# A hybrid S5 and attention step: local recurrence and half of the powers moved to VectorE

## The chip, the cores and the metric

One Trainium2 chip, all 8 cores, one launch. The time is device microseconds of the slowest core. Each core computes 64 prompt tokens of 512 and one of 8 sample sequences (4 tokens), that is 68 of its own; for the state and the keys and values it also reads the prompt up to its own tokens, a window of 516 columns.

## What is computed

```
z = rms_norm(x) @ w_in                       # u, q, k, v, f, two gates
u -> S5 branch: abar, bbar from a, dt, b; h[t] = abar*h[t-1] + bbar*u[t]   (complex, 64 groups x 64 states)
     y = Re(c h) + d*u; gelu; y * sigmoid(y @ w_glu + b_glu)
q, k, v, f -> attention with forgetting: softmax(q k / sqrt(128) + c_q - c_k) v, past keys by pages
x2 = x + (sigmoid(g1)*(y_ssm @ w_br_ssm) + sigmoid(g2)*(y_att @ w_br_att)) @ w_out
y  = x2 + (silu(xn2 @ w_gate) * (xn2 @ w_up)) @ w_down
```

All of it is float32. The 64 x 64 states of the S5 branch stand on 128 partitions in 32 tiles (STILES), real and imaginary part apart.

## The kernel before

**Weights and splits.** All weights pass as units of 128 x 1024 (512 KB). SP loads a unit into a raw slot (`load`), ScalarE writes its rounded hi part (`hi_to`, L393), VectorE the rest, lo = raw - hi, in place (`lo_to`, L401; the text calls this the split). TensorE multiplies hi by x_hi and x_lo, then, as the last third, lo by x_hi (`window_product` L425, or `product` L411 to L415). A slot is free when TensorE has used its unit. Before unit U_LATE there are 8 raw and 4 hi slots, from there to the gates 4 and 2 (the others become `hs` and `xo_hi`), from U_GATE on 10 and 4. `ahead[n]` is the last unit whose hi slot is free once unit n is used. ScalarE and VectorE make this split first in each step, so a step m of theirs starts behind TensorE's product m.

**Window steps.** The 48 window steps m (N_WIN tiles i of 128 outputs, two units each: m = 2i + s) give u (tiles 0 to 7), k (8 to 15) and v (16 to 23) for all 516 columns. From step Q_FROM on Q_EACH units of q follow in a step, behind the window's unit. Each engine has the 48 steps as one loop, and all other work of the phase is hung into steps by constants: TURN_STEP, BU_STEP, MIX_STEP and so on. The order of each engine is that loop's order, so a wait in a step holds all later steps of that engine. Per step VectorE has the split, on odd steps the tile's copy from PSUM (`window_tile`), and further `q_normed`, copies of u_nat and v_nat, for k the root's inverse (L1780).

**The state before the own tokens** comes from powers of abar: GpSimd builds them in 8 groups of 4 tiles (L662 to L684, 7 doublings of four operations each, two buffers `pw`), TensorE turns two tiles a step from TURN_STEP on (`turn_powers`) and sums u in 4 blocks (`sum_blocks`), ScalarE copies, VectorE multiplies by B and reduces (`times_b`, s_wp).

**The own tokens.** From BU_STEP on TensorE computes B u (`bu`), VectorE scales it into `hs` (`scale_bu`, s_hin). The 64 own tokens are 8 blocks of 8. GpSimd runs the recurrence inside all blocks at once, j = 1 to 7 (L719 to L736, in two halves of 16 tiles), then the four sample tokens (`advance`), the sum over the 4 past blocks, and the chain over the 8 own blocks (L773 to L777), which gives `h_in`, the state before each block; then s_hcar. VectorE waits for it at MIX_STEP and adds abar^(j+1) h_in to all tokens, one j a step (`add_blocks_of_states`, L1716 to L1722), then s_scan. The gate units' third and fourth hi slots and the cache pages wait for s_scan.

**Behind the window** 64 gate units, 8 + 16 + 16 + 32 + 176 + 88 units of the other weights and 32 cache pages follow. SP loads in the order of units.

Of the kernel before, what the change touches and what calls it, by code (L numbers as in the profile page):

```python
# [53 lines left out]
Q_FROM, Q_EACH = 1, 2  # L54


def u_win(m):

    return m + Q_EACH * min(max(m - Q_FROM, 0), UD)
# [18 lines left out]
HS_STEP = 28  # L78
# [6 lines left out]
TURN_STEP = 10  # L85
Q_TURN_STEP = 9
LATER_TILE = 13
B_STEP, C_STEP = 26, 32
BU_STEP = 29
SCAN = 8  # L90
Z_COL = 300
MIX_STEP = 39
# [49 lines left out]
def build(nc, a):  # L142
# [107 lines left out]
    h_part = at("h_part", [P, 2, 2, STILES // 2, SCAN], F32, o_v1)  # L250
# [235 lines left out]
    s_hcar = sem("states_in_blocks")  # L486
# [14 lines left out]
    s_pw, s_ptr, s_pn = sem("powers_ready"), sem("powers_turned"), sem("powers_nat_ready")  # L501
# [37 lines left out]
    with nc.Block() as block:  # L539

        @block.sync
        def _(sp):
# [11 lines left out]
            for m in range(1, N_WIN * UW):  # L554
# [41 lines left out]
        def _(pool):  # L596
# [65 lines left out]
            for w in range(STILES // BATCH):  # L662
                e = w % 2
                if w >= 2:
                    pool.wait_ge(s_ptr, BATCH // 2 * (w - 1))
                step.also(pool.memset(pw[:, e, 0, :, P - 1:P], 1.0))
                step(pool, pool.memset(pw[:, e, 1, :, P - 1:P], 0.0))
                own = slice(BATCH * w, BATCH * w + BATCH)
                for lv in range(7):
                    d = 1 << lv  # L670
                    n = min(d, PB - d)
                    src = pw[:, e, :, :, P - n:P]
                    factor = [a_pow[:, lv, c, own].unsqueeze(1).unsqueeze(3).broadcast_to([P, 2, BATCH, n])
                              for c in range(2)]
                    tr, ti = pw_t[:, 0, :, :, 0:n], pw_t[:, 1, :, :, 0:n]
                    step.also(pool.tensor_tensor(tr, src, factor[0], ALU.mult))
                    step(pool, pool.tensor_tensor(ti, src, factor[1], ALU.mult))
                    dst = slice(P - d - n, P - d)
                    step.also(pool.tensor_tensor(pw[:, e, 0, :, dst], pw_t[:, 0, 0, :, 0:n], pw_t[:, 1, 1, :, 0:n],
                                                 ALU.subtract))  # L680
                    step(pool, pool.tensor_tensor(pw[:, e, 1, :, dst], pw_t[:, 0, 1, :, 0:n], pw_t[:, 1, 0, :, 0:n],
                                                  ALU.add))
                step(pool, pool.tensor_copy(a_low[:, :, own, :], pw[:, e, :, :, P - 1 - SCAN:P - 1]))
                pool.sem_inc(s_pw, 1)  # L684
# [34 lines left out]
            for half in range(2):  # L719
                pool.wait_ge(s_hin, 4 * (half + 1))  # L720
                rows = slice(half * STILES // 2, (half + 1) * STILES // 2)
                own = blocks_of(rows)
                ar, ai = (a_bar[:, c, rows].unsqueeze(2).broadcast_to([P, STILES // 2, SCAN]) for c in range(2))
                for j in range(1, SCAN):
                    for c in range(2):
                        step.also(pool.tensor_tensor(h_part[:, 0, c, :, :], own[:, c, :, :, j - 1], ar, ALU.mult))  # L726
                        step.also(pool.tensor_tensor(h_part[:, 1, c, :, :], own[:, c, :, :, j - 1], ai, ALU.mult))  # L727
                    step.settle(pool)
                    for c in range(2):
# [1390 lines left out]
```

## Time and profile before

| | us |
|---|---|
| median of 3 runs | 1158.81 |
| lowest, highest | 1155.96, 1186.43 |
| the profiled execution | 1156.67 |
| its span (core 4; the cores lie at 1147.1 to 1154.8) | 1154.8 |
| busy in it: TensorE, VectorE, ScalarE, GpSimd | 1032.0, 801.0, 603.0, 285.5 |
| HBM read | 268.40 MB |

The granted clock is 0.963 to 0.969 on all cores. Times in rows are us from the start of the span. PE is TensorE, DVE VectorE, ACT ScalarE, POOL GpSimd, SP SyncE. "xN" is the number of instructions that a row merges; in brackets stands the idle time before it and what ended it.

### The profile page before, as it was taken

To read this page: it belongs to the slowest core of one execution; us is meant where nothing else is said; L and a number is where in the kernel's file an instruction comes from. 1 tells how busy PE (TensorE), PEld (TensorE's weight loads), DVE (VectorE), ACT (ScalarE), POOL (GpSimd) and SP (SyncE) were. 2 spreads that over 40 slices of the span, in tenths; PEclk is the share of its full clock that TensorE was granted. 3 is DMA by queue.
4 is the path that set the end of the run, shared out by engine and by line. 5 is a ranking of instruction groups with operands and counts; after the bars stand their busy time and mean duration, and the time that the engine had idled before them with its cause. 6 is when DMAs were issued, how large, how long until landed. Compare 5 with 4: busy or idle time off the path is not lost.

```text
span 1154.8 us, 16075 instructions; the slowest of 8 cores (1147.1 to 1154.8 us)
## 1 busy us (share of the span) xinstructions
PE 1032.0 (89%) x6196; PEld 700.4 (61%) x6196; DVE 801.0 (69%) x985; ACT 603.0 (52%) x722; POOL 285.5 (25%) x617
## 2 busy tenths in 40 slices
PE   4779999999994079899978899899999999999998
PEld 3668999999994077455534455454444444444444
DVE  5685455866840099577565698787878877777776
ACT  4523333441210014576476477867667666666665
POOL 1399088802599802002213000000000000000000
PEclk9989999999998589899989999999999999999999
DMA  9436323014221036999999999999999999999996
GB/s 275 130 114 184 126 73 110 20 55 120 75 92 41 0 104 212 326 271 289 330 320 316 314 329 328 332 321 328 329 324 337 324 329 329 327 331 326 321 337 225
DMA packets 75452, 270.64 MB, mean 234 GB/s; under 512 B 10140, under 2 KB 10308, under 8 KB 74540
## 3 DMA queue, kind: packets, MB, share of 16 engines
q1 hardware_dynamic: 68976, 251.12, 67.2%
q0 software_dynamic: 5248, 18.22, 5.1%
q8 instruction: 49, 0.80, 0.3%
q10 hardware_dynamic: 1152, 0.28, 0.1%
q14 instruction: 27, 0.22, 0.1%
HBM read 268.40 MB, written 1.18 MB: 233 GB/s over the span
## 4 chain that ended last, share of the span: by engine, by line
PE 41%; DMA 31%; DVE 13%; POOL 8%; ACT 3%; issue 3%; SPq 0%; POOLq 0%; DVEq 0%; ACTq 0%
PE ps L425 15%; DMA w_raw<-w_up 15%; DMA w_raw<-w_down 8%; PE ps L415 7%; PE ps L411 6%; PE ps L412 6%; DVE w_lo L401 6%; DMA w_raw<-w_gate 3%; ACT w_hi L393 3%; DMA page<-cache_v,idx 2%; DMA w_raw<-w_glu 2%; POOL hs L730 2%; POOL h_part L726 1%; POOL h_part L727 1%; PE ps L1128 1%
## 5 line engine op out<-in xcount | busy, mean ns | idle before, releaser
L401 DVE TENSOR_TENSOR w_lo<-w_raw,w_hi 128x1024 fp32r<-128x1024 f32 x464 | 566.1, 1231 | 265.6 <-ACT w_hi L393 255.9
L393 ACT ACTIVATE w_hi<-w_raw 128x1024 fp32r<-128x1024 f32 x464 | 488.2, 1058 | 436.5 <-PE ps L425 196.8
L425 PE MATMUL ps<-xn_hi,w_hi 128*128 128x258 f32 x768 | 163.7, 295 | 1.7 <-ACT w_hi L393 1.7
L425 PE MATMUL ps<-xn_lo,w_hi 128*128 128x258 f32 x768 | 158.9, 289 | 0.0
L425 PE MATMUL ps<-xn_hi,w_lo 128*128 128x258 f32 x768 | 102.4, 286 | 48.0 <-DVE w_lo L401 48.0
L411 PE MATMUL ps<-w_hi,x_hi 128*68 128x512 f32 x352 | 140.5, 399 | 4.5 <-ACT w_hi L393 3.9
L412 PE MATMUL ps<-w_hi,x_lo 128*68 128x512 f32 x352 | 138.6, 394 | 0.0
L425 PEld LDWEIGHTS ps<-xn_hi,w_hi 128*128 128x128 f32 x768 | 124.4, 196 | 4.6 <-issue 3.3
L425 PEld LDWEIGHTS ps<-xn_hi,w_lo 128*128 128x128 f32 x768 | 98.0, 193 | 48.2 <-DVE w_lo L401 48.2
L425 PEld LDWEIGHTS ps<-xn_lo,w_hi 128*128 128x128 f32 x768 | 123.3, 196 | 0.0
L415 PE MATMUL ps<-w_lo,x_hi 128*68 128x512 f32 x352 | 115.7, 410 | 6.4 <-DVE w_lo L401 1.5
L415 PEld LDWEIGHTS ps<-w_lo,x_hi 128*68 128x68 f32 x352 | 40.0, 138 | 66.3 <-DVE w_lo L401 56.1
L411 PEld LDWEIGHTS ps<-w_hi,x_hi 128*68 128x68 f32 x352 | 48.5, 138 | 51.1 <-ACT w_hi L393 19.5
L411 PE MATMUL ps<-w_hi,h_hi 128*68 128x512 f32 x176 | 70.2, 399 | 2.3 <-ACT w_hi L393 1.9
L412 PE MATMUL ps<-w_hi,h_lo 128*68 128x512 f32 x176 | 69.2, 393 | 0.0
L412 PEld LDWEIGHTS ps<-w_hi,x_lo 128*68 128x68 f32 x352 | 48.6, 138 | 26.4
L415 PE MATMUL ps<-w_lo,h_hi 128*68 128x512 f32 x176 | 58.0, 410 | 2.9 <-DVE w_lo L401 0.2
L411 PE MATMUL ps<-w_hi,xo_hi 128*68 128x512 f32 x128 | 52.9, 413 | 4.7 <-ACT w_hi L393 2.9
L412 PE MATMUL ps<-w_hi,xo_lo 128*68 128x512 f32 x128 | 51.2, 400 | 0.0
L1716 DVE TENSOR_TENSOR h_mix<-h_in,a_low 128x256 f32<-128x256 f32 x32 | 12.2, 444 | 54.7 <-POOLq L778 54.7
L787 POOL DMA_INDIRECT page<-cache_k,idx x16 | 19.4, 1214 | 90.9 <-PE ps L1312 89.1
L415 PE MATMUL ps<-w_lo,xo_hi 128*68 128x512 f32 x128 | 40.8, 400 | 1.1 <-DVE w_lo L401 0.4
(394 smaller groups left out, 1279.2 us busy)
## 6 DMA issues: line engine op xcount, KB each, us to landing
w_raw<-w_up SPq DMA_DIRECT2D x176, 512.0 KB
w_raw<-w_down SPq DMA_DIRECT2D x88, 512.0 KB
w_raw<-w_gate SPq DMA_DIRECT2D x64, 512.0 KB
w_raw<-w_kvu SPq DMA_DIRECT2D x48, 512.0 KB, 4.4
w_raw<-w_out SPq DMA_DIRECT2D x32, 512.0 KB
w_raw<-w_q SPq DMA_DIRECT2D x16, 512.0 KB, 4.9
w_raw<-w_br_ssm SPq DMA_DIRECT2D x16, 512.0 KB
w_raw<-w_br_att SPq DMA_DIRECT2D x16, 512.0 KB
```

The lines of the kernel that those rows point to most:

```text
L393: act.activation(w_hi[hi_slot[n]][:, :], w_raw[s][:, :], ACT.Copy).then_inc(s_hi, 1)
L401: eng.tensor_tensor(w_lo[s][:, :], w_raw[s][:, :], w_hi[hi_slot[n]][:, :].bitcast(F32), ALU.subtract)\
L411: pe.matmul(out, hi(KU * j + kt), whi[:, cols], start=j == 0 and kt == 0, stop=False)
L412: pe.matmul(out, lo(KU * j + kt), whi[:, cols], start=False, stop=False)
L415: mm = pe.matmul(out, hi(KU * j + kt), wlo[:, kt * NT:(kt + 1) * NT], start=False, stop=j == units - 1 and kt == KU - 1)
L425: mm = pe.matmul(ps[:, bank + half, 0:HT], w[:, kt * P:(kt + 1) * P], x[:, s * KW + kt, half * HT:(half + 1) * HT], start=first, stop=last)
L726: step.also(pool.tensor_tensor(h_part[:, 0, c, :, :], own[:, c, :, :, j - 1], ar, ALU.mult))
L727: step.also(pool.tensor_tensor(h_part[:, 1, c, :, :], own[:, c, :, :, j - 1], ai, ALU.mult))
L730: step.also(pool.tensor_tensor(own[:, c, :, :, j], own[:, c, :, :, j], h_part[:, 0, c, :, :], ALU.add))
L787: pool.indirect_dma_start(page[i % CACHE][:, :], None, a["cache_k" if i < N_PAGES else "cache_v"], bass.IndirectOffsetOnAxis(ap=idx[:, i % ...
L1128: mm = pe.matmul(ps[:, 5, m * 16 * BLOCKS:(m + 1) * 16 * BLOCKS], pw_nat[:, w % 2, s, g, :, :].rearrange("p c n -> p (c n)"), u_nat[:, w / ...
L1716: dve.also(eng.tensor_tensor(h_mix[:, f, c, :, :], h_in[:, c, :, :], a_j[f], ALU.mult))
```

## The change

- Q_EACH 2 to 4: q's 16 units follow the window's units of steps 1 to 4 instead of 1 to 8. `q_normed` and its parts move from step UD = 8 to Q_LAST = 4.
- TURN_STEP 10 to 6, Q_TURN_STEP 9 to 5, LATER_TILE 13 to 11, B_STEP 26 to 20, C_STEP 32 to 27, BU_STEP 29 to 24, HS_STEP 28 to 23, MIX_STEP 39 to 42; new: LOCAL_STEP 32.
- Groups 1, 3, 5, 7 of the powers are built by VectorE in steps 6, 10, 14, 18 (own scratch `pw_e`), with s_pwe beside s_pw; groups 0, 2, 4, 6 stay on GpSimd. The operations are the same.
- The recurrence inside the blocks moves from GpSimd to VectorE, over all 32 tiles at once, j = 1 to 7 in steps 32 to 35 (2, 2, 2, 1). GpSimd waits for it (s_loc) ahead of the chain over blocks.
- The states are added to the blocks in steps 42 to 45, two j a step.

```diff
-Q_FROM, Q_EACH = 1, 2
+Q_FROM, Q_EACH = 1, 4
+Q_LAST = Q_FROM + 2 * UD // Q_EACH - 1
...
-HS_STEP = 28
+HS_STEP = 23
...
-TURN_STEP = 10
-Q_TURN_STEP = 9
-LATER_TILE = 13
-B_STEP, C_STEP = 26, 32
-BU_STEP = 29
+TURN_STEP = 6
+Q_TURN_STEP = 5
+LATER_TILE = 11
+B_STEP, C_STEP = 20, 27
+BU_STEP = 24
+LOCAL_STEP = 32
...
-MIX_STEP = 39
+MIX_STEP = 42
...
+    pw_e = at("pw_e", [P, 2, 2, BATCH, P // 2], F32, o_a + 6 * T * 4)
...
+    def build_powers(eng, step, w, work):
+        e = w % 2
+        step.also(eng.memset(pw[:, e, 0, :, P - 1:P], 1.0))
+        step(eng, eng.memset(pw[:, e, 1, :, P - 1:P], 0.0))
+        own = slice(BATCH * w, BATCH * w + BATCH)
+        for lv in range(7):
+            d = 1 << lv
+            n = min(d, PB - d)
+            src = pw[:, e, :, :, P - n:P]
+            factor = [a_pow[:, lv, c, own].unsqueeze(1).unsqueeze(3).broadcast_to([P, 2, BATCH, n])
+                      for c in range(2)]
+            tr, ti = work[:, 0, :, :, 0:n], work[:, 1, :, :, 0:n]
+            step.also(eng.tensor_tensor(tr, src, factor[0], ALU.mult))
+            step(eng, eng.tensor_tensor(ti, src, factor[1], ALU.mult))
+            dst = slice(P - d - n, P - d)
+            step.also(eng.tensor_tensor(pw[:, e, 0, :, dst], work[:, 0, 0, :, 0:n], work[:, 1, 1, :, 0:n],
+                                        ALU.subtract))
+            step(eng, eng.tensor_tensor(pw[:, e, 1, :, dst], work[:, 0, 1, :, 0:n], work[:, 1, 0, :, 0:n], ALU.add))
+        step(eng, eng.tensor_copy(a_low[:, :, own, :], pw[:, e, :, :, P - 1 - SCAN:P - 1]))
...
-            for w in range(STILES // BATCH):
-                e = w % 2
-                if w >= 2:
+            for w in range(0, STILES // BATCH, 2):
+                if w:
                     pool.wait_ge(s_ptr, BATCH // 2 * (w - 1))
...
+                build_powers(pool, step, w, pw_t)
                 pool.sem_inc(s_pw, 1)
...
-            for half in range(2):
-                pool.wait_ge(s_hin, 4 * (half + 1))
...
-            pool.sem_inc(s_hcar, 1)
...
+            pool.wait_ge(s_loc, 1)
             ends = blocks_of(slice(0, STILES))[:, :, :, :, SCAN - 1]
...
-                pe.wait_ge(s_pw, w // 2 + 1)
+                pe.wait_ge(s_pwe if w // 2 % 2 else s_pw, w // 4 + 1)
...
-                    eng.wait_ge(s_hcar, 1)
+                    eng.wait_ge(s_ptr, W_STEPS)
...
+            def local_states(j):
+                at = [hs[:, :, :, 0:OWN_P].rearrange("p c s (b j) -> p c s b j", j=SCAN)[:, :, :, :, j + d]
+                      for d in (-1, 0)]
+                for f in range(2):
+                    for c in range(2):
+                        dve.also(eng.tensor_tensor(h_mix[:, f, c, :, :], at[0][:, c, :, :],
+                                                   a_bar[:, f, :].unsqueeze(2).broadcast_to([P, STILES, SCAN]),
+                                                   ALU.mult))
+                dve.settle(eng)
+                for c in range(2):
+                    dve.also(eng.tensor_tensor(at[1][:, c, :, :], at[1][:, c, :, :], h_mix[:, 0, c, :, :], ALU.add))
+                dve.settle(eng)
+                dve.also(eng.tensor_tensor(at[1][:, 0, :, :], at[1][:, 0, :, :], h_mix[:, 1, 1, :, :], ALU.subtract))
+                dve.also(eng.tensor_tensor(at[1][:, 1, :, :], at[1][:, 1, :, :], h_mix[:, 1, 0, :, :], ALU.add))
+                dve.settle(eng)
...
+                w = (m - TURN_STEP) // 2 + 1
+                if (m - TURN_STEP) % BATCH == 0 and 1 <= w < STILES // BATCH:
+                    if w == 1:
+                        eng.wait_ge(s_pw, 1)
+                    else:
+                        eng.wait_ge(s_ptr, BATCH // 2 * (w - 1))
+                    build_powers(eng, dve, w, pw_e)
+                    eng.sem_inc(s_pwe, 1)
                 if 0 <= m - BU_STEP < KH:
                     scale_bu(m - BU_STEP)
-                if 0 <= m - MIX_STEP < SCAN:
-                    if m == MIX_STEP:
-                        eng.wait_ge(s_hcar, 2)
-                        eng.wait_ge(s_bu, KH)
-                    add_blocks_of_states(m - MIX_STEP)
-                    if m == MIX_STEP + SCAN - 1:
-                        eng.sem_inc(s_scan, 1)
+                if m == LOCAL_STEP:
+                    eng.wait_ge(s_bu, KH)
+                for j in range(2 * (m - LOCAL_STEP) + 1, 2 * (m - LOCAL_STEP) + 3):
+                    if 1 <= j < SCAN:
+                        local_states(j)
+                        if j == SCAN - 1:
+                            eng.sem_inc(s_loc, 1)
+                if m == MIX_STEP:
+                    eng.wait_ge(s_hcar, 1)
+                for j in range(2 * (m - MIX_STEP), 2 * (m - MIX_STEP) + 2):
+                    if 0 <= j < SCAN:
+                        add_blocks_of_states(j)
+                        if j == SCAN - 1:
+                            eng.sem_inc(s_scan, 1)
```

## Rows read from the trace of the kernel before

**Rows 1.** Waits over the whole span, core 4: us in total, times, longest.

```profile
DVE h_mix L1716 <- POOLq L778: 54.7, 1, 54.7
```

**Rows 2.** Stretches: busy PE, PEld, DVE, ACT, POOL; granted clock, DMA share, GB/s.

```profile
0.00:447.00 447.00, 368.89 (x2891) 350.15 (x2892) 264.95 (x463) 131.51 (x224) 245.78 (x581) 0.93 0.33 102
447.00:1155.00 708.00, 663.08 (x3307) 350.25 (x3306) 536.05 (x523) 471.51 (x498) 39.74 (x36) 0.98 0.98 318
```

**Rows 3.** GpSimd in order of time: start, us, line, shapes.

```profile
302.17 0.49 POOL L726 TENSOR_TENSOR h_part<-hs,a_bar 128x128 f32<-128x128 f32 x1 [32.50 <-DVEq L1666]
...
368.03 0.45 POOL L709 TENSOR_TENSOR h_prod<-h_run,coef 128x128 f32<-128x128 f32 x1 [0.24 <-POOL hs L734]
...
383.39 0.39 POOL L771 COPY h_in<-h_run 128x32 f32<-128x32 f32 x2
...
401.45 0.39 POOL L776 COPY h_in<-h_run 128x32 f32<-128x32 f32 x2
```

**Rows 4.** TensorE in order of time: the lo thirds of window steps.

```profile
286.95 2.10 PE L425 MATMUL ps<-xn_hi,w_lo 128*128 128x258 f32 x16
...
294.54 2.11 PE L425 MATMUL ps<-xn_hi,w_lo 128*128 128x258 f32 x16
...
348.27 2.11 PE L425 MATMUL ps<-xn_hi,w_lo 128*128 128x258 f32 x16
...
354.09 2.10 PE L425 MATMUL ps<-xn_hi,w_lo 128*128 128x258 f32 x16
...
408.44 3.68 PE L425 MATMUL ps<-xn_hi,w_lo 128*128 128x258 f32 x16 [47.96 <-DVE w_lo L401]
...
445.12 2.10 PE L425 MATMUL ps<-xn_hi,w_lo 128*128 128x258 f32 x16
```

**Rows 5.** VectorE in order of time: one round of add_blocks_of_states, then a split.

```profile
421.37 1.43 DVE L1716 TENSOR_TENSOR h_mix<-h_in,a_low 128x256 f32<-128x256 f32 x4
422.83 1.17 DVE L1719 TENSOR_TENSOR hs<-hs,h_mix 128x256 f32<-128x256 f32 x2
424.04 0.64 DVE L1721 TENSOR_TENSOR hs<-hs,h_mix 128x256 f32<-128x256 f32 x1
...
425.25 1.23 DVE L401 TENSOR_TENSOR w_lo<-w_raw,w_hi 128x1024 fp32r<-128x1024 f32 x1
```

**Rows 6.** VectorE, groups of instructions by form, 267 to 447 us.

```profile
L401 DVE TENSOR_TENSOR w_lo<-w_raw,w_hi 128x1024 fp32r<-128x1024 f32 x19 | 23.9, 1259 | 26.0 <-ACT w_hi L393 25.7
L1780 DVE RECIPROCAL k_root<-k_root 128x516 f32<-128x516 f32 x4 | 13.5, 3378 | 1.9 <-ACT k_root L932 1.4
```

**Rows 7.** GpSimd's third group of powers, first and last instruction; VectorE's small operations.

```profile
143.80 0.10 POOL L666 MEMSET pw<- 128x4 f32 x1 [28.35 <-PE ps L1114]
...
157.18 0.24 POOL L683 COPY a_low<-pw 128x64 f32<-128x64 f32 x1
...
48.10 1.32 DVE L1534 SCALAR_TENSOR_TENSOR disc<-disc 128x32 f32<-128x32 f32 x6
```

**Rows 8.** TensorE, VectorE, ScalarE and GpSimd in order of time, the first steps.

```profile
45.83 0.45 PE L411 MATMUL ps<-w_hi,xn_hi 128*68 128x512 f32 x1
...
50.67 1.28 PE L1197 MATMUL ps<-sel_f,f_pad 128*128 128x8 f32 x10
...
136.45 0.60 PE L1114 MATMUL ps<-ident,pw 128*112 128x128 f32 x4
...
51.72 2.36 DVE L401 TENSOR_TENSOR w_lo<-w_raw,w_hi 128x1024 fp32r<-128x1024 f32 x2
...
55.42 0.23 ACT L886 ACTIVATE disc<-disc 128x32 f32<-128x32 f32 x1
...
98.48 1.12 POOL L683 COPY a_low<-pw 128x64 f32<-128x64 f32 x1
```

**Rows 9.** VectorE in order of time: the same pair of products, twice.

```profile
205.21 0.51 DVE L1643 TENSOR_TENSOR w_prod<-w_diag,b_state 128x128 f32<-128x128 f32 x2
...
212.99 1.75 DVE L1643 TENSOR_TENSOR w_prod<-w_diag,b_state 128x128 f32<-128x128 f32 x2
```

More of the change, by code:

```diff
@@ L53 @@
 N_WIN, N_GATES, N_GLU, N_BR, N_OUT, N_FFN, N_DOWN = 24, 8, 2, 4, 4, 11, 4
-Q_FROM, Q_EACH = 1, 2
+Q_FROM, Q_EACH = 1, 4
+Q_LAST = Q_FROM + 2 * UD // Q_EACH - 1
 def u_win(m):
-    return m + Q_EACH * min(max(m - Q_FROM, 0), UD)
+    return m + Q_EACH * min(max(m - Q_FROM, 0), Q_LAST - Q_FROM + 1)
 def u_q(n):
@@ L249, in build @@
     pw = at("pw", [P, 2, 2, BATCH, P], F32, o_v1)
-    h_part = at("h_part", [P, 2, 2, STILES // 2, SCAN], F32, o_v1)
+    pw_e = at("pw_e", [P, 2, 2, BATCH, P // 2], F32, o_a + 6 * T * 4)
     in_v = Area(o_v, o_v1)
@@ L485, in build @@
     s_ssum, s_ssev = sem("tile_squares_summed"), sem("square_sums_copied")
-    s_hcar = sem("states_in_blocks")
+    s_loc, s_hcar = sem("local_states_ready"), sem("states_in_blocks")
     s_wfg, s_f, s_fev = (sem(n) for n in (
@@ L500, in build @@
     s_vnew = sem("v_new_ready")
-    s_pw, s_ptr, s_pn = sem("powers_ready"), sem("powers_turned"), sem("powers_nat_ready")
+    s_pw, s_pwe, s_ptr, s_pn = sem("even_powers_ready"), sem("odd_powers_ready"), sem("powers_turned"), sem("powers_nat_ready")
     s_ws, s_wd, s_wp = sem("w_summed"), sem("w_copied"), sem("w_reduced")
@@ L568, in _ @@
                     sp.dma_start(b_state[:, :, :, :], a["b_state"]).then_inc(s_tab, 16)
-                if Q_FROM <= m <= UD:
+                if Q_FROM <= m <= Q_LAST:
                     for n in range(Q_EACH * (m - Q_FROM), Q_EACH * (m - Q_FROM + 1)):
@@ L661, in _ @@
             pool.wait_ge(s_ssum, KD)
-            for w in range(STILES // BATCH):
-                e = w % 2
-                if w >= 2:
+            for w in range(0, STILES // BATCH, 2):
+                if w:
                     pool.wait_ge(s_ptr, BATCH // 2 * (w - 1))
[L666 to L683, printed above, removed]
+                build_powers(pool, step, w, pw_t)
                 pool.sem_inc(s_pw, 1)
@@ L717, in blocks_of @@
                 return hs[:, :, rows, 0:OWN_P].rearrange("p c s (b j) -> p c s b j", j=SCAN)
-            for half in range(2):
-                pool.wait_ge(s_hin, 4 * (half + 1))
[L721 to L729, printed above, removed]
-                        step.also(pool.tensor_tensor(own[:, c, :, :, j], own[:, c, :, :, j], h_part[:, 0, c, :, :], ALU.add))
-                    step.settle(pool)
-                    step.also(pool.tensor_tensor(own[:, 0, :, :, j], own[:, 0, :, :, j], h_part[:, 1, 1, :, :],
-                                                 ALU.subtract))
-                    step(pool, pool.tensor_tensor(own[:, 1, :, :, j], own[:, 1, :, :, j], h_part[:, 1, 0, :, :],
-                                                  ALU.add))
-            pool.sem_inc(s_hcar, 1)
             pool.wait_ge(s_hin, KH)
@@ L893, in _ @@
                     roots()
-                if Q_FROM <= m <= UD:
+                if Q_FROM <= m <= Q_LAST:
                     for n in range(Q_EACH):
                         hi_to(act, ahead[u_win(m) + 1 + n])
-                if m == UD:
+                if m == Q_LAST:
                     act.wait_ge(s_rown, 1)
@@ L1178, in _ @@
                     sum_squares(3)
-                if Q_FROM <= m <= UD:
+                if Q_FROM <= m <= Q_LAST:
                     for n in range(Q_EACH * (m - Q_FROM), Q_EACH * (m - Q_FROM + 1)):
@@ L1737, in _ @@
                     window_tile(i)
-                if Q_FROM <= m <= UD:
+                if Q_FROM <= m <= Q_LAST:
                     for n in range(Q_EACH):
@@ L1743, in _ @@
                     log_sigmoid()
-                if m == UD:
+                if m == Q_LAST:
                     q_normed()
```

## The prediction

> **What bounds the kernel now.** I read the waits first, then the busy time of stretches, then the time order of GpSimd, TensorE and VectorE around the longest wait. The waits show VectorE held 54.7 us by GpSimd at one place [rows 1]. The stretches show two regimes [rows 2]: up to 447 us the DMA engines are a third busy (102 GB/s), behind it they are 98% busy at 318 GB/s. So the end of the kernel is the end of the 48 window steps plus a stretch that only bytes set, 1154.8 - 447 = about 708 us. What ends the window steps earlier ends the kernel earlier.
>
> The hole lies before 447. GpSimd runs the local recurrence from 302.17 to 368.03 (65.9 us), then the sample states and the sums over blocks to 383.4, then the serial chain over eight blocks to 401.8 [rows 3]; from the last h_in copies and the seven rounds of 2.58 us between them the chain alone is 18.1 to 18.4 us. VectorE, at step 39, waits for that in front of its next split, so the lo thirds stop: TensorE's lo third of step 42 starts at 408.44, after 47.96 us of idle time, and takes 3.68 us where its neighbours take 2.11 [rows 4]. From 348.27 to 354.09 a step without extras is 5.82 us; a turn of v adds 0.4 [rows 4]. Unheld, the lo third of step 42 would start at 354.09 + 5.82 + 0.4 = 360.3, and that of step 47 after five more steps, two turns and the small sums of step 43 (5 x 5.82 + 0.8 + 0.9 = 30.8) at 391.1; it starts at 445.12 [rows 4]. **The most there is to win is 54.0 us.**
>
> **The local recurrence on VectorE.** Seven rounds of 8 operations of 128x256 replace 2 x 7 rounds on GpSimd. The nearest rows are the eight rounds of add_blocks_of_states, of the same shapes and number: four multiplications in 1.43 us, two additions to hs in about 1.2, two more in 1.2, 3.85 us from 421.37 to 425.22 [rows 5]. The new multiplications differ in one thing: they read hs at every eighth element, as the additions do. So one costs between 0.36 us (the multiplication's row) and 0.6 (half of the additions' row) [rows 5], a round between 3.85 and 4.8. I take 4.2, nearer to the multiplications, since only one of three operands is strided, 29 us in all.
>
> They stand in steps 32 to 35, two rounds each, one in the last. There only two hi slots are left, so the split of unit m+2 waits for step m to be used, and TensorE needs it 2 us before the end of step m+2. I count from the end of product 31, with ends of products at 7.6, 13.4, 20.1, 25.9, 32.2, 38.0 (a step with the B product and the sum of k squares is 7.59 us, from 286.95 to 294.54 [rows 4]). VectorE per step has one split (1.2, [rows 6]), on odd steps a tile (0.8) and up to step 33 the root of k (3.38 us [rows 6] and a multiplication, 4.2). It comes out of step 31 at 9.6. Step 32: 1.2 + 8.4 = 19.2. Step 33: 1.2 + 0.8 + 8.4 + 4.2 = 33.8. The split of step 34 ends at 35.0, needed at 30.2: **4.8 us of stall**. Step 34 ends at 43.4, the next split at 44.6, needed at 40.8: 3.8. Step 35 (one round, tile, copy) ends at 50.3, the next split at 51.5, needed at 50.8: 0.7. Sum 9.3. With rounds of 3.85 it is 6.7, with 4.8 about 14. Some operations will meet GpSimd (below): I take **10**.
>
> **What is late next.** The chain over blocks starts at the end of local work (step 35) and needs 18.4 us [rows 3]; step 42 is six steps of 5.8 to 6.2 behind. Even if GpSimd did nothing of its sample states and block sums (368.0 to 383.4, 15.4 us) before, 34 us would fit into some 36. I cost this wait at 0; without the cover each us is a us.
>
> **The states by blocks, two j a step, steps 42 to 45.** Same 31 us of operations, but 7.7 a step instead of 3.85, beside steps of 5.8 to 6.2. Counted in the same way (splits 1.2, tiles 0.8 and copies 0.7 on odd steps) VectorE leaves steps 42, 43 and 44 some 3, 6.5 and 9.6 us behind the moment at which its next split could start, and only the split of unit 47 comes late, by 1.8: **2** (0 to 5). VectorE then leaves step 46 some 7 us behind TensorE. The first gate unit waits for it, but by then eight transfers (13 us at the rate of [rows 2]) and six cache pages are under way, so this delays no byte: 0.
>
> **Powers.** One group on GpSimd takes 13.6 us (143.80 to 157.4 [rows 7]). On VectorE it is 31 operations over 2664 elements per partition: at 1.2 ns an element (1024 in 1.23 us [rows 6]) 3.2 us, plus a fixed part of 0.1 to 0.18 each (six dependent 32-element operations take 1.32 us [rows 7]), 3 to 5.6: between 6 and 9, I take 7, four times. At steps 6, 10, 14, 18 four hi slots give VectorE over two steps of slack, and its load over two steps there (two splits 2.4, a tile 0.8, two products with B 4, a copy 0.7) is 8 of 14.6 us, a step with its turning and summing being 7.3. GpSimd starts its groups behind the turns of steps 7, 11 and 15 and is asked for them at 10, 14 and 18: 22 us for 13.6. Cost 0 (0 to 10). TensorE's own work of turning and summing is only moved: 0.
>
> **q four at a time.** Now TensorE does q units 0 and 1 from 45.83 on, 1.4 us each, and goes on to the sums of rows, which end at 51.9 [rows 8]. With four, q units 2 and 3 (weight units 4 and 5) come first. Their splits stand behind magnitude() on VectorE and start at 51.72 [rows 8]; so TensorE waits 3.4 us, uses them at 54.7, and its sums end at 57.9, 6 us later. ScalarE's roots and sines (55.42 [rows 8]) move by 6 to 61.8, and only then is unit 6 split: TensorE, which had a whole window product here, idles 5 us. Later the split behind log_sigmoid() holds the fourth q unit of step 3 by 2.5 us, where 4 us were lost before. I followed the rest in the same way to the end of step 5, 108.0. From there the work that the kernel before has done when its product 10 ends, at 136.4 [rows 8], is four products and two turns (24.2), the turn of q with a short wait (1.4) and one product more (5.8): 139.4. **Cost 3** (-2 to 8). The first powers, ready at 99.6 [rows 8], are ready at 106, step 6 ends at 115: no wait. The queue of SP: ident, b_f and b_state now stand behind the load of step 3's unit, which waits for a slot until 48.6; they land near 55, wanted at 77: 0. At step 20 SP waits for the eighth sum of blocks, about two steps beyond where its eight slots would let it go; unit 20 then has a step and a half for 5 us: 0. At step 27 the wait is covered by the slot's own.
>
> **Fewer gate units ahead.** The four late slots are now taken from step 23 on, so the first of them is last used by step 47, not 44. SP loads in order: two gate units are in flight before the window ends, in the kernel before five (slots 8, 9, 0, 1, 2). Three units of 0.524 MB at 318 GB/s [rows 2] are **4.9**, paid in full since this stretch is bound by bytes.
>
> B u from step 24 needs the decay at step 23, which came 7 us after the end of its step, when the next one ends: 0 to 1, taken as 0. The smaller hi ring from step 23 costs nothing alone: steps 24 to 31 do the same as 29 to 33 did before, 7.2 us a step on either engine.
>
> **Sum.** 54.0 - 10 - 2 - 3 - 4.9 = 34 us. The profiled execution is 1156.67 us (span 1154.8), 2 below the median shown and 1 above its lowest. 1156.7 - 34 = 1122.6, rounded to **1122 us**, 3% less.
>
> **Where the Trainium skill speaks against the change.** VectorE operations of two SBUF inputs meet GpSimd: a pair of 128x128 products took 0.51 us at 205.21 and 1.75 at 212.99, when GpSimd had large operations of its own [rows 9]. "SBUF — State Buffer", Who interferes with whom, states that the two engines share one port pair as an exclusive lock, held for the whole instruction. By that rule both new blocks of VectorE work meet GpSimd, and the powers most; it is rival 3 below. The same page (Door 1) says that a stride past a 16-byte line is paid; the additions' 0.6 against 0.36 agrees, and the local rounds would by it be nearer to 4.8 us, the stall 14, the time 1127.
>
> **Rivals.** (1) VectorE's overload is absorbed: rounds of 3.85 us and more slack than I count. For it: in the old mixing steps one round, a split, and a tile or copy filled VectorE and TensorE was not held [rows 4, 5]. Against: 14 us of work beside some 6 in step 33. 54 - 5 (gate units alone) = 49: 1108 us. (2) Contention only in the local rounds: each of 56 operations costs 0.88 (half of 1.75 [rows 9]) instead of 0.52, 20 us more stall, gain 14: 1143. Against: GpSimd has there only small operations, for 15 us. (3) Slower: the lock holds in the powers as well. The 124 operations then cost 0.88 instead of 0.23, 109 us instead of 28, against some 54 us that steps 6 to 21 leave VectorE; 55 us overrun. 54 - 10 - 20 - 2 - 8 - 5 - 55 = -46: 1203. It ends above the old time from some 0.6 us per operation on. Against: the pair of [rows 9] at 0.51 us ran beside GpSimd unharmed, and a group of VectorE (from 4 us behind a step's end, for 7) overlaps GpSimd's next (from 0.4 us behind the next step's end) for 4 us only. (4) The change doesn't remove the wait: h_in late at step 42. Priced above; 1130 if it is 8 us late.
>
> **How the numbers follow.** Forecast 0.73, rival 1 0.10, rival 2 0.08, rival 3 0.04, rival 4 0.05. The forecast's own terms span: local 6.7 to 14, early -2 to 8, mixing 0 to 5, powers 0 to 10: 1110 to 1136. For 8 in 10, 1108 to 1138. Faster by over 2% (below 1135.6) 0.88, within 2% 0.09, slower 0.03. About 2% is what this measurement tells from no change.
>
> **What would show it.** Right: no idle time of VectorE before h_mix at step 42; the last lo third of the window near 411 us instead of 445; TensorE waits for splits at steps 34 to 36, some 10 us in sum; a local round of 3.9 to 4.8 us; a group of powers 6 to 9 us; 98% DMA share behind. Wrong: local rounds above 5 us, TensorE waiting for powers in steps 8 to 20, or a DMA stretch longer than 715 us.

## The result, and the profile after

| | before | after |
|---|---|---|
| median | 1158.81 us (of three runs) | 1141.32 us (of four, 1140.22 to 1146.05) |
| ratio to before | 1 | 0.9862, 95% interval 0.983 to 0.9894 |
| span of the profiled execution | 1154.8 | 1139.9 (core 1; cores 1137.1 to 1139.9) |
| start of the last lo third of the window | 445.12 | 423.55 |
| busy: TensorE, VectorE, ScalarE, GpSimd | 1032.0, 801.0, 603.0, 285.5 | 1036.6, 854.1, 603.8, 203.3 |

Some executions of a kernel are longer by some per cent, with a lower granted clock on one die; all times, ratios and intervals here are of the others. The kernel became 1.4% faster (1.1 to 1.7%), 16 to 18 us, where 34 us were forecast: half the gain, and outside the range (1108 to 1138).

The first stretch of the changed kernel, up to step 47's lo third, and the one behind it (us, busy time and number of each engine, granted clock, DMA share, GB/s):

```profile
0.00:423.50 423.50, 372.81 (x2875) 352.34 (x2875) 308.96 (x627) 130.50 (x223) 161.05 (x345) 0.96 0.34 102
423.50:1139.90 716.40, 663.75 (x3321) 348.34 (x3321) 545.18 (x540) 473.31 (x499) 42.25 (x36) 0.99 0.98 317
```

The rates are those of [rows 2]. The second stretch, from step 47's lo third to the end, is not shorter but longer: 716.4 us against 709.7. That is over the 715 us which the prediction named as a sign of being wrong. The hole is gone. VectorE waits for no h_in any more; its longest total is the ordinary wait for ScalarE's high half. GpSimd now waits for VectorE's local rounds:

```profile
DVE w_lo L403 <- ACT w_hi L395: 233.7, 250, 9.4
POOL h_in L759 <- DVEq L1771: 22.4, 1, 22.4
```

TensorE in order of time (start, us, and in brackets the idle time and its releaser), for comparison with [rows 4]:

```profile
51.03 1.04 PE L417 MATMUL ps<-w_lo,xn_hi 128*68 128x512 f32 x2 [3.27 <-DVE w_lo L403]
62.74 0.77 PE L427 MATMUL ps<-xn_hi,w_hi 128*128 128x258 f32 x2 [4.91 <-ACT w_hi L395]
...
211.28 2.10 PE L427 MATMUL ps<-xn_hi,w_lo 128*128 128x258 f32 x16
218.30 1.96 PE L1245 MATMUL ps<-stage,ones 128*128 128x258 f32 x4 [3.64 <-DVE u_nat L1782]
224.69 2.09 PE L427 MATMUL ps<-xn_hi,w_lo 128*128 128x258 f32 x16
...
253.39 2.10 PE L427 MATMUL ps<-xn_hi,w_lo 128*128 128x258 f32 x16
258.24 1.16 PE L1130 MATMUL ps<-uz,b_t 128*128 128x272 f32 x4 [2.74 <-DVEq L1820]
264.58 2.08 PE L427 MATMUL ps<-xn_hi,w_lo 128*128 128x258 f32 x16
...
333.42 2.10 PE L427 MATMUL ps<-xn_hi,w_lo 128*128 128x258 f32 x16
347.68 3.81 PE L427 MATMUL ps<-xn_hi,w_lo 128*128 128x258 f32 x16 [7.86 <-DVE w_lo L403]
358.31 3.70 PE L427 MATMUL ps<-xn_hi,w_lo 128*128 128x258 f32 x16 [2.88 <-DVE w_lo L403]
366.14 2.08 PE L427 MATMUL ps<-xn_hi,w_lo 128*128 128x258 f32 x16
371.92 2.10 PE L427 MATMUL ps<-xn_hi,w_lo 128*128 128x258 f32 x16
...
415.67 2.11 PE L427 MATMUL ps<-xn_hi,w_lo 128*128 128x258 f32 x16
423.55 2.21 PE L427 MATMUL ps<-xn_hi,w_lo 128*128 128x258 f32 x16 [1.90 <-DVE w_lo L403]
433.24 0.69 PE L413 MATMUL ps<-w_hi,xo_hi 128*68 128x512 f32 x1 [7.04 <-DVE stage L1683]
```

The lo thirds are those of steps 19, 20, 24, 25, 35 to 39, 46 and 47. Each is set against a step without a wait:

- Steps 19 to 20: 13.4 us, 8.0 in the kernel before: **5.4**. The sum of the k squares waits for the bank that u_nat's copy empties.
- Steps 24 to 25: 11.2, where 6.7 is the time without the wait (the kernel "order" below): **4.5** (3.8 in the mean of the cores). B u waits for the decay.
- Steps 35 to 38: 14.3, 10.6 and 7.8 where 6.2, 5.8 and 6.2 are needed: 8.0 + 4.8 + 1.6 = **14.5**, VectorE's local rounds. Part of it is slower work behind the wait: the lo third at 347.68 takes 3.81 us instead of 2.10, with a granted clock of 0.50 from 347.6 to 351.5, the lower level of 1.2 GHz, after 7.6 us in which TensorE did nothing.
- Step 39 lies at 371.92, before at 342.04: 29.9 later. Less the three above, **5.5** is left for the early part (4.7 in the mean of the cores). From 39 to 47 it takes 51.6 where the forecast's counts gave 49.1 without a wait: **2.5**, of it the 1.90 of the mixing.

So the window ends 32.4 us behind the 391.1 that it would reach unheld; the forecast had 15 (10 + 2 + 3). With 6.7 in the second stretch: 54.0 - 32.4 - 6.7 = 14.9 us, the difference of the two spans. VectorE around step 19, and from step 23 on:

```profile
210.53 0.06 DVE L468 MEMSET pw<- 128x4 f32 x1 [0.18 <-DVE w_sum L1636]
...
217.12 0.20 DVE L484 COPY a_low<-pw 128x64 f32<-128x64 f32 x1
217.46 0.69 DVE L1782 COPY u_nat<-ps 112x512 f32<-112x512 f32 x1
...
249.79 1.66 DVE L403 TENSOR_TENSOR w_lo<-w_raw,w_hi 128x1024 fp32r<-128x1024 f32 x1 [4.22 <-ACT w_hi L395]
...
253.48 3.38 DVE L1802 RECIPROCAL k_root<-k_root 128x516 f32<-128x516 f32 x1 [1.42 <-ACT k_root L920]
256.89 0.76 DVE L1803 SCALAR_TENSOR_TENSOR k_t<-k_t,vecs,k_root 128x516 f32<-128x516 f32 x1
257.56 0.15 DVE L1818 COPY tot_past<-ps 128x1 f32<-128x1 f32 x1
257.75 0.29 DVE L1819 TENSOR_SCALAR decay<-decay,tot_past 128x128 f32<-128x128 f32 x1
```

A group of powers takes 6.8 us, as forecast, but the copy that TensorE wants is queued behind it. The two short operations of the decay stand behind 4.2 us of k's root, and that behind a split which waited 4.22 us for its high half; from step 23 on (HS_STEP) only two hi slots are left. Last, the local rounds, the second and third of seven:

```profile
325.85 2.33 DVE L1704 TENSOR_TENSOR h_mix<-hs,a_bar 128x256 f32<-128x256 f32 x4
328.22 1.27 DVE L1709 TENSOR_TENSOR hs<-hs,h_mix 128x256 f32<-128x256 f32 x2
329.53 0.68 DVE L1711 TENSOR_TENSOR hs<-hs,h_mix 128x256 f32<-128x256 f32 x1
330.09 0.71 DVE L1712 TENSOR_TENSOR hs<-hs,h_mix 128x256 f32<-128x256 f32 x1
...
332.65 2.34 DVE L1704 TENSOR_TENSOR h_mix<-hs,a_bar 128x256 f32<-128x256 f32 x4
```

The four multiplications take 2.33 us, 0.58 each, where the contiguous ones of [rows 5] take 0.36. A round takes 4.9 us (4.7 to 5.3 over the seven).

### The profile page after: what moved, and what is told of

It is laid out like the page before. It is cut to its first block, busy times and chain, and to the rows that moved or that the text cites. A ratio compares the mean times of both kernels' runs of the same rounds, so it can differ in the third digit from the quotient of the medians.

```text
span 1139.9 us, 16016 instructions; the slowest of 8 cores (1137.1 to 1139.9 us)
## 1 busy us (share of the span) xinstructions
PE 1036.6 (91%) x6196; PEld 700.7 (61%) x6196; DVE 854.1 (75%) x1165; ACT 603.8 (53%) x722; POOL 203.3 (18%) x381
## 4 chain that ended last, share of the span: by engine, by line
PE 40%; DMA 34%; DVE 18%; ACT 4%; issue 3%; POOL 0%; SPq 0%; DVEq 0%; ACTq 0%; POOLq 0%
PE ps L427 17%; DMA w_raw<-w_up 16%; DMA w_raw<-w_down 8%; DVE w_lo L403 7%; PE ps L417 7%; PE ps L413 5%; PE ps L414 5%; ACT w_hi L395 3%; DMA w_raw<-w_gate 3%; DMA page<-cache_v,idx 3%; DMA w_raw<-w_glu 2%; DVE h_mix L1704 1%; PE ps L1116 1%; DVE h_mix L1722 1%; DMA w_raw<-w_out 1%
## 5 line engine op out<-in xcount | busy, mean ns | idle before, releaser
L417 PEld LDWEIGHTS ps<-w_lo,h_hi 128*68 128x68 f32 x176 | 19.6, 138 | 34.2 <-DVE w_lo L403 31.0
L413 PEld LDWEIGHTS ps<-w_hi,h_hi 128*68 128x68 f32 x176 | 24.2, 137 | 26.3 <-ACT w_hi L395 8.5
```

Of the source, the lines that this page charges most:

```text
L413: pe.matmul(out, hi(KU * j + kt), whi[:, cols], start=j == 0 and kt == 0, stop=False)
L417: mm = pe.matmul(out, hi(KU * j + kt), wlo[:, kt * NT:(kt + 1) * NT], start=False, stop=j == units - 1 and kt == KU - 1)
```

## The experiments

The experiments ran in four sets on four chips. The chips differ by 1% (the kernel before at 1147.2, 1146.8, 1155.5 and 1158.2 us), so ratios to the kernel before are compared, each from its own set. The changed kernel has 0.9862 in the result above, 0.9905 (0.985 to 0.9961) in the second set and 0.9866 (0.9846 to 0.9885) in the fourth. It did not run in the first set (q four at a time, "order", "contig", "spread") nor in the third ("mag", "best3", "best4"), so what those gain over it goes across chips, and the traces have to bear it out. Its stretch behind step 47's lo third was 716.7 us in the result, 703.8 in the second set (706 to 717 had been expected) and 712.3 in the fourth (means of the cores).

**q four at a time, alone.** Kernel before with Q_EACH 4 and Q_LAST.

```diff
-Q_FROM, Q_EACH = 1, 2
+Q_FROM, Q_EACH = 1, 4
```

> The kernel before with q four units at a time, nothing else. Theory A: the early order costs 6 to 8 us (steps 1 to 5), all of it carried to the end, since the hole behind the GpSimd chain starts as much later: 1165 us beside 1159 for the kernel before, last lo third of the window near 451 instead of 445. Theory B, the prediction's term: 3 us, 1162, last lo third near 448. Theory C, the early order costs nothing and the loss of the changed kernel up to step 18 is the powers' on VectorE: 1159, 445.

Measured: 1151.8 us, ratio 1.0036 (1.002 to 1.0051), 4 us slower. Step 39 lies 4.1 later than before (346.15), and the window ends at 450.74, 5.6 later; the last 1.5 come behind the hole, which the changed kernel does not have. In the mean of the cores step 39 is 4.2 later, beside the 4.7 that the budget leaves, so the forecast's 3 was too low by 1 to 2.5. TensorE's early waits, at the places predicted:

```profile
51.52 0.68 PE L416 MATMUL ps<-w_lo,xn_hi 128*68 128x512 f32 x2 [3.29 <-DVE w_lo L402]
63.30 0.77 PE L426 MATMUL ps<-xn_hi,w_hi 128*128 128x258 f32 x2 [4.91 <-ACT w_hi L394]
89.98 0.69 PE L416 MATMUL ps<-w_lo,xn_hi 128*68 128x512 f32 x2 [2.70 <-DVE w_lo L402]
```

**Two waits reordered on VectorE.** u_nat's copy ahead of the powers, the decay ahead of k's root.

```diff
+                t = i - 2 - KU_TILE
+                if s == 0 and 0 <= t < KH:
+                    eng.wait_ge(s_utr, t + 1)
...
                 w = (m - TURN_STEP) // 2 + 1
...
+                if i == LATER_TILE:
+                    eng.wait_ge(s_lat, 1)
...
                 h = i - 1 - KK_TILE
```

> The changed kernel with two VectorE reorderings: the copy of u_nat ahead of the group of powers in its step, and the decay ahead of the root of k in step 23. Theory A: TensorE's two waits there (3.6 us before the sum of k squares of step 19, 2.7 us before the first B product in step 24, with the slower products behind each about 5.4 and 4.5 us) go and nothing takes their place: 10 us less, 1131. Theory B: the root of k's squares in the same steps holds TensorE nearly as long, so the waits are renamed and the time stays at 1138 to 1141.

Measured: 1122.8 us, ratio 0.978 (0.9755 to 0.9805). By the ratios that is 9 to 10 us under the changed kernel (14 by 0.9905), for 9.9 in the budget; in the mean of the cores the window ends at 412.6 instead of 422.2. Both waits are gone; the lo thirds of steps 19, 20, 24 and 25 are 8.0 and 6.7 apart:

```profile
210.95 2.10 PE L427 MATMUL ps<-xn_hi,w_lo 128*128 128x258 f32 x16
218.95 2.11 PE L427 MATMUL ps<-xn_hi,w_lo 128*128 128x258 f32 x16
...
247.68 2.11 PE L427 MATMUL ps<-xn_hi,w_lo 128*128 128x258 f32 x16
254.41 2.10 PE L427 MATMUL ps<-xn_hi,w_lo 128*128 128x258 f32 x16
```

**The stride.** The local multiplications read eight neighbouring elements instead of every eighth; the recurrence is not computed.

```diff
-                        dve.also(eng.tensor_tensor(h_mix[:, f, c, :, :], at[0][:, c, :, :],
+                        dve.also(eng.tensor_tensor(h_mix[:, f, c, :, :], hs[:, c, :, 0:SCAN],
```

> The changed kernel, but the four multiplications of a local round read eight adjacent elements of hs instead of every eighth (so the recurrence is not computed, the operations, sizes and engines are the same). Theory A: the stride costs the difference, a multiplication takes 0.36 us instead of 0.58, a round 3.85 instead of 4.8, and 7 x 0.9 = 6.5 us of the 14.5 us lost go: 1135. Theory B: GpSimd's operations beside it cost the difference: multiplications stay near 0.58 us, 1141.

Measured: ratio 0.9828 (0.9804 to 0.9852), 4 us under the changed kernel, within the intervals; the trace decides. The four multiplications of a late round:

```profile
346.64 1.43 DVE L1704 TENSOR_TENSOR h_mix<-hs,a_bar 128x256 f32<-128x256 f32 x4
```

In the late rounds of the changed kernel the four take 2.22 to 2.33 us, here 1.43, the value of [rows 5]: away from GpSimd's work the stride is the whole difference. TensorE's largest wait falls from 7.86 to 5.48, and steps 35 to 39 take 33.4 us instead of 38.7 in the mean of the cores. Beside GpSimd's work (up to about 341 us) the four took 1.60 to 2.05, so contention adds 0.2 to 0.6 us to an early round here.

**One local round a step, steps 32 to 38.**

```diff
-                for j in range(2 * (m - LOCAL_STEP) + 1, 2 * (m - LOCAL_STEP) + 3):
+                for j in range(m - LOCAL_STEP + 1, m - LOCAL_STEP + 2):
```

> The changed kernel with one local round a step in steps 32 to 38 instead of two a step in 32 to 35. Theory A: the 14.5 us lost at steps 36 to 38 are a short overload, VectorE having 15 us of work in step 33 beside 6 of TensorE; spread out it fits, 12 to 14 us less, 1128, and the chain over blocks (some 22 us) ends just about step 42, with a wait of 0 to 3 us. Theory B: what is short is VectorE's time over the whole phase (34 us of rounds), so the loss only moves to steps 38 to 40: 1138 to 1141. Theory C: h_in comes late at step 42 and VectorE waits 8 us or more there: 1134.

Measured: ratio 0.9868 (0.9837 to 0.9898), no gain to be seen. The local stalls are gone (step 39 lies at 360.0, 12 us sooner), but the chain over blocks starts at 372.3 instead of 363.8 and now VectorE waits for it at step 42, and TensorE for VectorE at step 45:

```profile
395.58 2.27 DVE L1722 TENSOR_TENSOR h_mix<-h_in,a_low 128x256 f32<-128x256 f32 x4 [11.13 <-POOLq L766]
```

```profile
405.46 3.81 PE L427 MATMUL ps<-xn_hi,w_lo 128*128 128x258 f32 x16 [6.21 <-DVE w_lo L403]
```

So rival 4 of the prediction (h_in late at step 42) is real one variant away. The chain took 23 us, not 18.4, and 24 in the changed kernel, where the steps between cover it.

**The powers back on GpSimd**, all else as changed.

```diff
-            for w in range(0, STILES // BATCH, 2):
-                if w:
+            for w in range(STILES // BATCH):
+                if w >= 2:
...
-                pe.wait_ge(s_pwe if w // 2 % 2 else s_pw, w // 4 + 1)
+                pe.wait_ge(s_pw, w // 2 + 1)
...
-                    build_powers(eng, dve, w, pw_e)
```

> All eight groups of powers on GpSimd again, the rest as changed. In the changed kernel GpSimd stands idle for 12.6, 14.2 and 14.1 us between its four groups of 14.8 us each, so alone it would finish eight groups from 89 at about 89 + 24 + 7 x 15 = 218 us, and step 20 (224.7), which wants the eighth, does not wait. Theory A: VectorE's half of the powers was needed for nothing that can be seen; TensorE waits 0 to 5 us for powers, while the 5.4 us wait of the sum of the k squares at step 19 (u_nat's copy behind the powers on VectorE) goes: the time falls by 3 to 6 us. Theory B (the prediction: powers on VectorE cost nothing and are what allows the turn from step 6): without them TensorE waits about 10 us in steps 8 to 20, and the time rises by 5 us or more.

Measured: 1126.2 us, ratio 0.9785 (0.9693 to 0.9876), against 0.9905 (0.985 to 0.9961) of the changed kernel in the same set. The intervals overlap, but the trace decides the mechanism: TensorE waits nowhere for powers or u_nat (no such wait from 111 to 253 us), and the lo thirds of steps 19 and 20 are 8.0 apart again, on every core. GpSimd makes eight groups from 89 to 213 us with hardly a pause; three of its starts:

```profile
113.80 0.11 POOL L468 MEMSET pw<- 128x4 f32 x1 [0.16 <-POOL a_low L484]
126.28 0.10 POOL L468 MEMSET pw<- 128x4 f32 x1 [0.57 <-PE ps L1102]
140.94 0.10 POOL L468 MEMSET pw<- 128x4 f32 x1 [1.05 <-PE ps L1102]
```

VectorE's half of the powers was needed for nothing and cost the 5.4 us of step 19.

**The local recurrence back on GpSimd**, in whole rounds, behind the last B u; VectorE has none.

```diff
             pool.wait_ge(s_hin, KH)
+            for j in range(1, SCAN):
+                local_states(j)
             pool.wait_ge(s_h0, 16)
...
-            pool.wait_ge(s_loc, 1)
```

> The local recurrence on GpSimd instead of VectorE (same instructions, same order, after the last B u), the rest as changed. The kernel before needed 65.9 us for it on GpSimd (302.17 to 368.03) in half-sized operations; whole rounds should take 7 x 7 to 9 = 50 to 65 us. It starts near 313, so ends near 365 to 378, the steps and blocks behind it end 15 + 10 + 18 us later, near 408 to 421, and VectorE, which reaches the mixing at 380 (its local stalls of 14.5 us are gone), waits 28 to 41 us there. Theory A (the move of the local recurrence to VectorE is worth the difference): TensorE's step 47 comes 10 to 22 us later than in the changed kernel, and the time is 10 to 22 us longer, about the time of the kernel before. Theory B (the window's slots take up the wait, as the early turn made the margin): within 5 us of the changed kernel.

Measured: 1143.4 and 1147.1 us, beside 1146.8 of the kernel before and 1140.9 of the changed one (medians); two runs are too few for an interval. That is about the time of the kernel before, and less of a loss than the 10 to 22 us expected. GpSimd's rounds take 8.1 us each, 57 in all, and VectorE waits 28 us for the chain:

```profile
408.08 2.27 DVE L1723 TENSOR_TENSOR h_mix<-h_in,a_low 128x256 f32<-128x256 f32 x4 [27.96 <-POOLq L785]
```

```profile
417.80 3.81 PE L427 MATMUL ps<-xn_hi,w_lo 128*128 128x258 f32 x16 [22.82 <-DVE w_lo L403]
```

In the mean of the cores step 47 comes at 435.7, behind 422.2 to 425.8 in the changed kernel and ahead of 444.4 in the kernel before. The rest of the change thus ends the window 9 us sooner, and pays 7 to 10 us for it in the second stretch (below, term 5). As far as two runs tell, all of the net gain is in the move of the local recurrence.

**HS_STEP 24 instead of 23.** `-HS_STEP = 23`, `+HS_STEP = 24`.

> HS_STEP 24 instead of 23: three more units get their raw slots before the window ends. Theory A (the prediction's term: three fewer gate units fetched ahead cost 3 x 1.63 us of the stretch behind the window): the stretch from step 47's lo third to the end shrinks by 4.9 us, the time by 4 to 5 us (0.4%). Theory B (the transfers of the window are limited otherwise, the units are fetched late anyway): under 1 us. Theory C: the slots of the states are needed by B u at step 24, so the states wait for the units of the window that still hold them, and a wait of some us appears on VectorE at step 24: no gain.

Measured: ratio 0.984 (0.974 to 0.994), not told apart from 0.9905 by its interval. In the traces the stretch behind step 47 is 698.7 us (mean of eight cores) against 703.8: 5.1 less (7.3 on cores 0 to 3), 4.9 expected. But the count behind the term was wrong. SP's loads of w_gate up to step 47's lo third, in the kernel before, the changed kernel and this one:

```profile
418.33 26.20 SPq L377 DMA_DIRECT2D w_raw<-w_gate  x9
```

```profile
398.53 0.90 SPq L379 DMA_DIRECT2D w_raw<-w_gate  x2
```

```profile
396.58 22.48 SPq L379 DMA_DIRECT2D w_raw<-w_gate  x9
```

Seven units, not three, lie between them. At 318 GB/s seven are 11.5 us. Here they do not all count, since with nine or ten units loaded the queue stops again until the mixing is over: in the 10 us from 431.54 it moves 221 GB/s, where the changed kernel in its second 10 us moves 303. Summed over the DMA records of all eight cores, 214.2 MB are left 40 us behind the lo third, against 215.5: 1.3 MB or 4 us.

The step has a second effect, which the expectation did not name. TensorE's wait for the decay at step 24 is gone, with VectorE's order unchanged:

```profile
257.96 1.16 PE L1130 MATMUL ps<-uz,b_t 128*128 128x272 f32 x4
```

The lo thirds of steps 24 and 25 are 7.0 us apart on all eight cores, instead of 9.7 to 11.2. So that wait comes from the smaller hi ring and VectorE's order together.

**The magnitude moved behind two splits.** `magnitude()` on VectorE goes from ahead of step 1 into it.

> The magnitude of the f products on VectorE moved behind the two splits of window step 1, so that w_lo of q's first unit no longer stands behind it. Theory A (each early wait of TensorE is on the path): the 3.3 us wait at 51 us goes and step 7 comes 2 to 3 us earlier, the time falls by 2 to 3 us. Theory B (the four q units of a step are limited by ScalarE's high halves): the wait is only passed to the next one (4.9 us at 63 becomes 7 to 8), and step 7 comes at the same time.

Measured: ratio 0.9846 (0.9833 to 0.9859) against 0.9866 (0.9846 to 0.9885) in another set: 2 us at best, within the intervals. The 3.3 us wait is gone and the 4.91 stays as it is; step 7 comes at 118.9 in the mean of the cores, beside 121.7 to 123.4 in the kernels with the old place.

**Repairs together.** Powers on GpSimd, decay first, magnitude moved, HS_STEP 24; once with one local round a step from 31 and mixing from 43 (best3), once with the rounds as changed (best4).

> Four repairs together with all powers on GpSimd: decay ahead of the k root, the magnitude moved, HS_STEP 24, and one local round a step from step 31 with the mixing from step 43. If the terms add: 5.4 (step 19) + 2.7 (step 24) + 2.5 (magnitude) + 5 (slots) + 10 to 14 (local stalls), less up to 3 for later mixing: 27 to 30 us under the changed kernel, ratio to the kernel before about 0.963. If the local stalls only move behind the mixing (as with the rounds spread from step 32 and mixing from 42), 15 to 17 us, ratio about 0.973.

> The same repairs without the spreading: two local rounds a step from 32 and mixing from 42 as in the changed kernel. 5.4 + 2.7 + 2.5 + 5 = about 15.6 us under the changed kernel, ratio about 0.973. The difference to the kernel with the rounds spread and the mixing a step later is what the spreading is worth: 10 us or more by the one reading, nothing by the other.

Measured: 0.9726 (0.9706 to 0.9746; 1122.43 us) and 0.9729 (0.9713 to 0.9746; 1124.03 us). Both beat the kernel before by 2.7% and the changed one by 1.4%. The spreading brings step 47 to 398.8 instead of 409.0 in the mean of the cores, and gives it all back: the stretch behind is 717.1 instead of 705.5. Gate 0 of best3, and its DMA in the stretch before:

```profile
419.08 0.69 PE L413 MATMUL ps<-w_hi,xo_hi 128*68 128x512 f32 x1 [15.88 <-DVE stage L1682]
```

```profile
400.00:410.00 10.00, 3.10 (x24) 2.65 (x23) 9.80 (x21) 2.12 (x2) 0.00 (x0) 0.79 0.87 264
410.00:420.00 10.00, 0.92 (x3) 0.53 (x4) 9.59 (x20) 1.81 (x2) 1.09 (x3) 0.50 0.01 1
```

TensorE and the weight queue both stand still behind VectorE's mixing; the third and fourth hi slots and the cache pages wait for s_scan.

**Mixing rounds left out.** The changed kernel without rounds 6 and 7 (mix6), and best3 without rounds 4 to 7 (spread_mix4): those states lack the share of the blocks before. The changed kernel ran once more beside them (after_third).

```diff
-                        add_blocks_of_states(j)
+                        if j < 6:
+                            add_blocks_of_states(j)
```

> The changed kernel without the last two of the eight mixing rounds (the states 6 and 7 of each block lack the share of the blocks before). In the changed kernel they run on VectorE from 424.08 to 431.8, and the rest of the last window tile (stage, 432.50) and gate unit 0's low half (433.10) stand behind them; TensorE waits 7.04 us there (1.76 in the kernel before). Theory A (that wait delays the stream of weights, since the raw slots of the gates' units come free only by VectorE's splits, and the DMA queue stands idle from 410 to about 429): the wait falls to about 1.8, the stretch from step 47's lo third to the end shrinks by 5 us, the time by 4 to 6 us. Theory B (the prediction: the gate units lie in their raw slots, so a late gate 0 delays no byte): the wait falls and the time stays within 1 us.

> The kernel with the four repairs and one local round a step, mixing from step 43, without the last four mixing rounds (the states 4 to 7 of each block lack the share of the blocks before). There TensorE reached step 47 at 400.6, 8 to 13 us sooner than the same kernel with two rounds a step, but waited 15.9 us at gate 0 behind the mixing, and both took the same time. Theory A (that wait gave the gain of the spreading back): without four rounds (15.4 us) it falls to 2 to 3 us and the time by 12 to 14 us, to a ratio of about 0.961 to the kernel before. Theory B (the end is set by the stream of weights, whose start the window's end does not move): within 2 us of 0.973.

> The changed kernel on this chip, beside the two above. The stretch behind step 47's lo third was 716.8 us (mean of the cores) on one chip, 703.8 on a second, so the differences of this set are read against this one: ratio to the kernel before 0.986 to 0.990.

Measured: mix6 0.9864 (0.9845 to 0.9883), after_third 0.9866: no difference, though gate 0 starts 3.5 to 4.3 us behind step 47's lo third instead of 9.7. In both the queue goes on with the gate units 2.2 to 3.0 us behind that lo third, on every core, when the window's last product has freed their slots. So that wait is free, as the prediction had it. spread_mix4 0.9601 (0.9584 to 0.9617): 14 us under best3 by the ratios, as theory A had it. Its gate 0 starts 14.4 us sooner, and its DMA does not stop:

```profile
410.00:420.00 10.00, 10.00 (x45) 5.20 (x44) 8.79 (x9) 8.16 (x9) 3.77 (x4) 1.00 0.99 318
```

A wait at gate 0 cost nothing while the queue was held by the window, and about its full length beyond.

## Why the prediction was wrong

The frame held. The hole of 54.0 us went, h_in was there before step 42, the second stretch is set by bytes (98%), and stalls came at three steps in a row, where the count had them. Right in size: the powers group (6.8 us, 7 forecast) and the mixing (2). Rivals 2 and 3 fall: by their 0.88 us an operation a local round would take 7 us and a group of powers 27. The costs were 19 us too small. By terms:

1. **"Powers. Cost 0"** failed: 5.4 us. The count compared VectorE's load with TensorE's step and asked who waits for the powers; it did not ask who waits for what is queued behind them. u_nat's copy was, and from step 19 on TensorE's k sums use its bank. Shown by "order" and by the powers on GpSimd.
2. **"0 to 1, taken as 0"** for the decay, and **"The smaller hi ring from step 23 costs nothing alone"**, failed together: 4.5 us (3.8 in the mean of the cores). The delay of 7 us read in the trace was not carried into the new step, and with two hi slots the split ahead of it comes late as well. Either repair takes the wait away: the decay ahead of k's root ("order", 9 to 10 us with the term above), or the small ring a step later (HS_STEP 24).
3. **"I take 4.2" for a local round** was mis-sized: 4.9 us, stalls 14.5 instead of 10. The choice between 0.36 and 0.6 for a multiplication went to the wrong end: with one strided operand a multiplication took 0.58 us, nearly the 0.6 of the additions. The alternative that the prediction named (4.8 us, stall 14) is what came. The Trainium skill ("SBUF — State Buffer", Door 1) states that a stride past a 16-byte line is paid; this case agrees, with 0.58 against 0.36 in "contig".
4. **"Cost 3"** for q four at a time was mis-sized: 5.5 in the budget, with each wait where it was put. q alone measured 4.1 at step 39 and 4 us in the time, so 1.4 of the 5.5 (0.5 in the means of the cores) are not shown to be q's.
5. **"Three units ... 4.9"** was mis-sized: 6.7 on the profiled cores, 9.6 in the mean of the cores (716.7 and 707.1). On the chip of the first set "order", "spread" and "contig", with the slots of the changed kernel, have 703.2 to 704.0 and q alone 696.2: 7.0 to 7.8. The units were miscounted (two are under way instead of nine, not two instead of five), and until the window's last product frees its slots the queue stands still. The first 10 us behind the lo third, before and after, end in 315 and 155 GB/s:

```profile
445.12:455.12 10.00, 8.24 (x49) 5.96 (x48) 9.69 (x15) 5.98 (x6) 5.10 (x6) 1.00 0.95 315
```

```profile
423.55:433.55 10.00, 2.96 (x21) 2.71 (x22) 9.68 (x22) 3.23 (x4) 1.09 (x3) 0.82 0.62 155
```

Summed over the DMA records of all cores, 40 us behind the lo third 215.8 MB are left in the changed kernel and 213.1 in the kernel before (of 270.7 in all). The 2.7 MB more are 8.5 us at 318 GB/s, beside the 7.0 to 9.6 measured. So the rule of the term (what is not loaded ahead is paid at the stream's rate) held and its count did not; mix6 excludes the late gate 0 as a cause.

In terms, measured less forecast, with 0.5 for steps 39 to 47: 5.4 + 4.5 + 4.5 + 2.5 + 0.5 + 1.8 = 19.2 us, the difference between the forecast gain (34.1) and the profiled one (14.9). What put the result outside the range was not one rival but the sum of small terms set near their lower ends, two of them to zero. The range was also added up wrongly: the upper ends named for the terms (14, 8, 5 and 10, with 4.9 for the gate units) leave 12 us of the 54.0, a time of 1145, where the prediction wrote 1136. The measured time lies inside what its own terms allow.

## What to carry to other kernels

When a block of work moves to an in-order engine, list what is queued behind it and each waiter of those, before pricing the block itself; 5.4 us hung on a 0.7 us copy. Ask of each moved part whether it is needed at all: half the powers on VectorE bought nothing, since GpSimd had 14 us pauses. And a gain at one stage counts only as far as the next holder allows: spreading the rounds ended the window 10 us sooner and was worth nothing, since VectorE was not through with the mixing when the window's slots came free; with four mixing rounds left out the time fell by 14 us.

## What the runs showed of the hardware

- A VectorE multiplication of 128x256 f32 took 0.56 to 0.58 us with one input read at every eighth element and 0.36 with neighbouring elements, both with a contiguous output.
- The same local round took 4.9 us on VectorE and 8.1 on GpSimd, 1.7 times; the powers group 6.8 and 12 to 15, about twice.
- Small GpSimd operations stretched beside VectorE's two-input ones. Four 128x32 products took 0.89 us with VectorE waiting ("local_gpsimd", from 381.76) and 1.87 to 2.32 beside local rounds and splits (changed kernel, 325.93 to 337.0); a pair of copies of the chain over blocks took 2.30 us beside VectorE's split at 375.71 in "spread", and 0.39 at 381.04. Such stretched operations make up the chain's 23 us instead of 18.
- VectorE lost less beside these small operations (2.53 against 2.22 to 2.33 us for four multiplications; 1.60 to 2.05 against 1.43 in "contig"), but more beside GpSimd's long ones (1.75 against 0.51 for the pair of [rows 9]). The Trainium skill ("SBUF — State Buffer", Who interferes with whom) states that the ports which the two engines share are an exclusive lock. That the operations of both grew agrees; which of them paid more was different in the two places.
